# Two query products moved to other PSUM banks, the own squares summed on TensorE, and a later first score, in an eight-core streaming encoder step

**Trace summary.** One profiled execution on the slowest core, in us unless ns is written; L12 is line 12 of the kernel. 1 busy time (PEld: TensorE's weight loads), 2 busy tenths in 40 slices (PEclk: granted clock), 3 DMA queues, 4 the chain that ended last, 5 costly groups with the idle time before them and its releaser, 6 DMA issues.

```text
span 426.0 us, 7452 instructions; the slowest of 8 cores (422.9 to 426.0 us)
## 1 busy us (share of the span) xinstructions
PE 413.4 (97%) x2925; PEld 382.0 (90%) x2925; DVE 235.0 (55%) x512; ACT 180.9 (42%) x356; POOL 94.1 (22%) x164
## 2 busy tenths in 40 slices
PE   6999979999999999999999999999999999999997
PEld 6999979889789888878896788999999999999997
DVE  1467867987599889999789741533222222220000
ACT  2457654464349699699952347412100000000000
POOL 1011002111458888865413000000000000000000
PEclk9799989999999999999999999999999999999999
DMA  7999944401301300108999952778778888776882
GB/s 185 315 292 297 319 166 148 149 5 45 98 3 49 101 0 0 52 0 238 327 337 294 141 182 63 252 265 266 263 275 262 275 265 274 265 239 189 268 269 77
DMA packets 28489, 79.98 MB, mean 188 GB/s; under 512 B 4400, under 2 KB 10648, under 8 KB 28200
## 3 DMA queue, kind: packets, MB, share of 16 engines
q1 hardware_dynamic: 28456, 79.52, 60.3%
HBM read 76.59 MB, written 2.91 MB: 187 GB/s over the span
## 4 chain that ended last, share of the span: by engine, by line
PE 83%; DVE 10%; ACT 3%; issue 2%; DMA 2%; SPq 0%; DVEq 0%; ACTq 0%
PE ps L596 20%; PE ps L849 20%; PE ps L862 10%; PE ps L744 4%; PE ps L745 3%; PE ps L743 3%; PE ps L678 3%; PE ps L680 3%; PE ps L679 3%; PE ps L770 3%; PE ps L714 2%; DVE buf L1156 2%; DMA buf<-in_x 2%; PE ps L695 2%; PE ps L790 1%
## 5 line engine op out<-in xcount | busy, mean ns | idle before, releaser
L596 PEld LDWEIGHTS ps<-buf,buf 128*128 128x128 f32 x768 | 99.4, 190 | 4.8 <-issue 4.6
L596 PE MATMUL ps<-buf,buf 128*128 128x144 f32 (+1 forms) x768 | 100.8, 290 | 0.2 <-DVE buf L1475 0.2
L849 PE MATMUL ps<-buf,buf 128*128 128x144 f32 x704 | 86.6, 286 | 0.0
L849 PEld LDWEIGHTS ps<-buf,buf 128*128 128x128 f32 x704 | 86.4, 190 | 0.0
L678 PE MATMUL ps<-buf,buf 128*128 128x346 f32 (+1 forms) x120 | 41.6, 346 | 2.9 <-issue 2.3
L1291 DVE TENSOR_SCALAR_CACHE_REDUCE buf<-buf,buf 128x1024 uint8<-128x1024 f32 (+1 forms) x34 | 43.4, 1277 | 0.9
L862 PE MATMUL ps<-buf,buf 128*128 128x144 f32 x352 | 43.3, 286 | 0.0
L862 PEld LDWEIGHTS ps<-buf,buf 128*128 128x128 f32 x352 | 43.2, 190 | 0.0
L1038 ACT ACTIVATE buf<-buf,buf 128x1040 uint8<-128x1040 f32 x32 | 37.0, 1156 | 6.7 <-DVE buf L1313 3.4
L680 PE MATMUL ps<-buf,buf 128*128 128x346 f32 (+1 forms) x120 | 39.2, 327 | 0.0
L679 PE MATMUL ps<-buf,buf 128*128 128x346 f32 (+1 forms) x120 | 39.2, 326 | 0.0
(11 more groups left out here) (173 smaller groups left out, 568.5 us busy)
## 6 DMA issues: line engine op xcount, KB each, us to landing
buf<-in_w_main SPq DMA_DIRECT2D x92, 512.0 KB, 5.3
buf<-in_w_down SPq DMA_DIRECT2D x16, 512.0 KB, 6.4
buf<-in_w_kv SPq DMA_DIRECT2D x9, 512.0 KB, 8.4
buf<-in_x SPq DMA_DIRECT2D x8, 433.0 KB, 10.5
buf<-in_w_down SPq DMA_DIRECT2D x8, 384.0 KB, 4.6
buf<-in_cache_k SPq DMA_DIRECT2D x1, 2048.0 KB, 16.1
buf<-in_cache_v SPq DMA_DIRECT2D x1, 2048.0 KB, 21.7
bias_scr<-buf SPq DMA_DIRECT2D x1, 1536.0 KB, 6.0
```

The lines of the kernel that those rows point to most:

```text
L596: l = mm(dst, w[:, k0 + k], v, start=k == 0, stop=k == len(src) - 1)
L849: l = mm(dst, tile(step)[:, k], h2[:, k], start=k == 0, stop=k == KD - 1)
```

**Starting point.**

- time, median of 3 runs: 445.45 us (429.81 to 446.66)
- profiled execution, its own time: 427.78 us
- its span on the slowest core: 426.0 us (cores 422.9 to 426.0)
- TensorE busy in the span: 413.4 us (97%)
- VectorE, ScalarE, GpSimd busy: 55%, 42%, 22%
- TensorE busy, 50 to 55 / 55 to 60 / 80 to 90 us: 4.48 / 3.23 / 8.98 us
- granted TensorE clock, 10 to 20 / 50 to 55 / 55 to 60 / 60 to 65 us: 0.66 / 1.00 / 0.79 / 0.86
- DMA share, 10 to 20 / 20 to 30 / 30 to 40 us: 0.97 / 0.99 / 0.95

**Reference program.**

```python
def _layer(x, ...):
    h = _rmsnorm(x, norm_mix_g)
    q, k, v, iq, ik, iw, glu, ga, gc = jnp.split(h @ w_in, splits, axis=-1)
    q = _rmsnorm(q.reshape(B, T, N_HEADS, HEAD_DIM), q_norm_g)
    k = _rmsnorm(k.reshape(B, T, N_HEADS, HEAD_DIM), k_norm_g)
    ik = _rmsnorm(ik, idx_k_norm_g)
    ...
    idx_logits = jnp.einsum('bqhd,bsd->bqhs', iq, ikeys) * (IDX_DIM ** -0.5)
    score = jnp.einsum('bqhs,bqh->bqs', jax.nn.relu(idx_logits), iw)
    _, sel = lax.top_k(jnp.where(admissible, score, NEG), top_k)
    ...   # attention over the selected keys, with a relative bias
    ...   # convolution branch, gates, output product
    return x + (silu(h2 @ w_ffn_gate) * (h2 @ w_ffn_up)) @ w_ffn_down, ...
```

**Modification.** TensorE sums the squares of the eight own tiles itself in one PSUM sum, where VectorE added five and three tiles first; five idle products follow where there were four and six. Units 1 and 2 get banks 4 and 5, so that units 3, 4 and on take turns in three banks without them, and `norm`, which writes banks 4 to 6, waits until units 0 to 2 have been emptied. VectorE empties units 1 and 2 ahead of its last addition of squares. The score of head 0 stands before the last of the eight steps of its unit, where it stood before the fifth; heads 3 and 6 stay before the fifth.

```diff
-KEEP_AWAKE = (4, 6)
+KEEP_AWAKE = 5
...
+ASIDE_BANKS = {("unit", 1): 4, ("unit", 2): 5}
...
     for s in JOBS:
+        if s in ASIDE_BANKS:
+            bank[s], before[s] = ASIDE_BANKS[s], None
+            continue
         ring = RING - 1 if s[0] in ("unit", "ms") or s in [("value", t) for t in range(3)] else RING
...
             def norm_own():
 
                 pe.wait_ge(S("ones_made"), 3)
-                for e in range(2):
-                    pe.wait_ge(S("esq_summed"), e + 1)
-                    l = mm(bank(7, EXT), ones_d, esum[:, e], start=e == 0, stop=e == 1)
-                    if e:
-                        l.then_inc(S("own_ms_made"), 1)
-                    idle_work(KEEP_AWAKE[e])
+                for e, (k0, k1) in enumerate(X_PARTS):
+                    pe.wait_ge(S("esq_made"), e + 1)
+                    for k in range(k0, k1):
+                        l = mm(bank(7, EXT), ones_d, esq[:, k], start=k == 0, stop=k == KD - 1)
+                l.then_inc(S("own_ms_made"), 1)
+                idle_work(KEEP_AWAKE)
...
             def norm():
 
                 pe.wait_ge(S("xsq_summed"), KD - 1)
+                pe.wait_ge(S("q_made"), 4 * 3)
...
-                    if k == KD // 2 and h in INSIDE:
+                    if k == (KD // 2 if h else KD - 1) and h in INSIDE:
                         head_score(h)
...
-            for e, (k0, k1) in enumerate(X_PARTS):
-                dve.wait_ge(S("esq_made"), e + 1)
-                ve.tensor_reduce(esum[:, e], esq[:, k0:k1].rearrange("p k t -> p t k"), AX.X, ALU.add)\
-                    .then_inc(S("esq_summed"), 1)
...
                 if k == KD - 1:
+                    unit_done(1)
+                    unit_done(2)
                     add_squares()
...
             x_low(7)
-            unit_done(1)
-            unit_done(2)
             convolve(6)
```

More of the change, by code:

```diff
@@ L383, in build @@
         esq, o = place(KD * EXT, o).rearrange("p (k t) -> p k t", k=KD), o + KD * EXT
-        esum, o = place(2 * EXT, o).rearrange("p (e t) -> p e t", e=2), o + 352
+        o += 352
         ssum, o = place(T, o), o + T
```

**Forecast.** TensorE was taken to bound the kernel nearly everywhere, 97% busy. Gains of 1.0 us and some 0.4 us, 1.4 us together, from the median of 445.45 gave 444.0 us, range 427 to 447.

**Effect.** Change in run time: +0.73%.

The changed kernel is slower by 0.7%: ratio 1.0073 to the kernel before, 95% interval 1.0055 to 1.0092. Its median is 432.66 us over 6 runs (432.02 to 495.01), that of the kernel before over the same 6 rounds 437.63 us (429.21 to 495.86). Single executions of either kernel have a lower TensorE clock on one die and take up to 495 us; the ratio leaves them out, which is why it can stand above 1 while the medians stand the other way round. The profiled execution took 432.25 us, with a span of 430.5 us on core 3 (428.1 to 430.5 over the cores).

The account below looks back on a forecast made before the run.

Parts of the forecast that it names:

- the GLU products begin 1 to 3 us sooner: At the start, before the own sum of squares: the 2.9 us wait shrinks, products begin 1 to 3 us sooner, most not kept.
- The 0.4 us that the sum had for this: Smaller term of the predicted gain: some 0.4 us, added to 1.0 us for the wait before the first score.
- the bank's wait turns into one for the bias table: Unit 4's 2.3 us wait goes, but returns as about 3 us before the bias product, awaiting VectorE's table at about 61.8.
- this stage, from unit 4 to the first index score, gives 0 to 1 us: Unit 4 ends about 4 us sooner, the bias product starts at 61.9 instead of 62.55; net gain 0 to 1 us.
- the low clock behind the wait: After the wait of about 3 us before the bias product: "perhaps again" a low clock, with no size given.
- its rival: Longer wait before the bias product lowers the clock through the norm; last sum 2 us later, 446.5 us; slower 0.04.
- VectorE carries the chain from there to the first score: From 63.53 us up to the first score, VectorE, not TensorE, was said to carry the chain.
- the first score's wait is gained whole: TensorE's 1.0 us wait before the first score is filled by nine products of the same unit, all 1.0 us gained.

**Why the prediction was wrong.**

**Main cause.** TensorE goes from unit 4, the first product for the index key, over the bias product and the sums of squares of all frames to unit 5, the second product for the index key. The change made it wait 3.0 us ahead of the bias product, and behind that wait its clock stood at half rate for 12.5 us on the profiled core, through the sums of squares and half of unit 5. With idle products in that wait and nothing else altered, the clock stayed at full rate there, on seven of the eight cores, and the time went from 1.0073 to 0.9949 of the kernel before. The clock alone is thus worth some 1.2%, about 5 us; without its fall the change is a gain.

**The number.** The forecast was 444.0 us, 1.4 us faster; by the ratio of 1.0073 the kernel became about 3 us slower. That the median of 432.66 us lies within 427 to 447 says nothing for the forecast: the range was made to span the spread of the runs, 429.81 to 446.66 us, many times the change.

**That the GLU products begin 1 to 3 us sooner and most of it is not kept: right, but for what was kept.** With the reductions off VectorE the own sum of squares began, on the profiled cores, 1.10 us behind the landing of x instead of 2.82, and the GLU products began 2.2 us sooner in the median of the cores of one execution each, though later on the profiled one. By the last of the four query products nothing was left: its mean of squares ended at 53.5 to 55.6 us on the eight cores, and at 52.8 to 54.5 us before. The 0.4 us that the sum had for this was not found; what held the products up was not tried.

**That the bank's wait turns into one for the bias table: right.** The prediction put the table's end at 61.8 us, the product's start at 61.9 and the wait at about 3 us. They came at 61.9, 62.0 and 3.0. A step off the busy engine (VectorE's addition of squares, moved behind the emptying of unit 2) held up the next thing that TensorE needed, so the 3.5 us that unit 4 gained were waited away, but for 0.5 us.

**That this stage, from unit 4 to the first index score, gives 0 to 1 us: the step that failed.** The prediction named the low clock behind the wait as "perhaps" and put it at nothing in the sum. Only its rival had it, with a last sum of squares 2 us later. It came on all eight cores, and it cost 5.9 us on the profiled one. From the start of the bias product to the end of the last sum of squares took 9.47 us instead of 5.11, which is 4.36 us lost. From there to the mean of squares behind the unit with the first score, a point that every version passes, took 19.41 us, against 17.88 where the idle products kept the clock up, so unit 5 at half rate lost 1.53 us more. Over all eight cores the whole way, from the bias product to that mean of squares, took 27.5 to 28.8 us, against 22.8 on the seven cores where the filled wait kept the clock up, so 4.7 to 6.0 us were lost. The kernel before had itself shown that such a wait has a price: behind its 2.3 us wait the clock was at 0.79 and 0.86 in the next two windows of 5 us. A longer wait one step later, with the sums of squares behind it, belonged in the sum and not only in the rival. The Trainium skill, in TensorE: Matmul & The Clock Gate, section "Why this matters for your kernels", advises against long idle gaps between bursts of matmuls because the clock falls back to the lower rate. The traces here agree, with a granted clock of 0.50 from 65 to 70 us behind the 3.0 us gap, and 1.00 where the gap was filled. In the kernel before, a gap of 2.3 us was followed by a lower clock on six of the eight cores.

**That VectorE carries the chain from there to the first score: no longer.** In the changed kernel the stretch from the bias product to 100 us is TensorE's own work; VectorE waited 4.28 us for the last sum of squares. So what the clock cost there was not hidden behind VectorE: of the 4.5 us between the spans of the two profiles, 4.09 stand at the mean behind the first score.

**That the first score's wait is gained whole: right.** The kernel before took 19.14 us between the last sum of squares and the mean behind the first score, and 17.88 with the late score at full clock, which is 1.26 us for the 1.0 us wait and what stood beside it. With the own sums and the late score alone the kernel took 0.9971 of the time before, 1.2 us less; the prediction had 1.4 us for the two, and the traces put nearly all of it on the score: from the bias product to the mean behind it took 22.8 us on six of the eight cores, where it took 24.1 before.

**The balance.** From the bias product's start to the mean behind the first score, on the slowest cores: 0.54 us sooner at its start, 4.36 and 1.53 us lost to the clock, 1.26 us gained at the score: 4.09 us later, and the two chains show 86.80 and 90.89 us.

**The mending.** With VectorE's bias table made between the emptying of units 1 and 2, where VectorE stood idle for 1.56 us, TensorE did not wait for it, and the whole change took 0.9902 of the time before (0.9873 to 0.9931). That is some 0.5%, 2 us, below the kernel with the wait filled, though the two intervals just overlap. On core 2 the clock stayed at 1.00, and the mean behind the first score came at 82.46 us; with the wait filled it came at 84.92 us on the slowest core. Idle products saved the clock, but not the time of the wait itself. So the freed banks were worth having; the order of VectorE's work behind them was what spoilt them.

**What stays open.** In one further run of the changed kernel three cores had a mean clock of 0.996 and took 423.7 to 426.1 us, the other five 0.984 to 0.988 and 428.5 to 431.1 us. That fits a clock that fell on five of the cores only, but no trace of that run was taken, and what decides between them was not tried.

**What to carry to other kernels.**

When a wait of TensorE is removed, look for what its next step waits for, and move that work with it: a wait that is only carried down the line can come back longer, and in front of a worse stretch. Price a TensorE wait by the clock behind it as well as by its length; here a wait of 3.0 us cost 5.9 us behind it on the slowest core, and 4.7 to 6.0 us over the eight. Where the wait can't be removed, products of no use put into it are a cheap cure: 13 of them moved this kernel from 0.7% slower to 0.5% faster. Making the awaited table sooner did more, 1.0% faster.

**What the runs showed of the hardware that was not expected.**

The low clock outlasted the wait by far and not by the same time in each case. In the kernel before, after 2.3 us of waiting, the products of unit 4 ran slowly from 58.0 to 61.4 us on the profiled core; in the changed kernel everything from 62.0 to 74.5 us did, although TensorE waited nowhere in that stretch. What ran there first was the bias product, the index weights and the sums of squares.

Nor is the fall certain: in the same execution of the kernel before, with the same 2.3 us wait, core 5 kept a clock of 1.00 from 55 to 65 us, where core 2 had 0.83. And it does not need such a wait. With the wait filled by idle products the clock of core 5 fell to 0.50 at about 64 us, and with the bias table made early that of core 4 did at about 62 us, although TensorE had waited no more than 0.4 us at a time in the 5 us before. On both the fall came at the end of the 18 one-column products (128x1) of the sum of squares. Whether these products also kept the clock low in the changed kernel was not tried.

The start shows a gain that the times alone hide. From 10 to 15 us the clock was below 1.00 on six of eight cores in the kernel before and on four of eight with only the banks and the order of the emptying changed; in both VectorE adds the own squares first. In the four profiles in which TensorE sums them itself it was below 1.00 on one core of 32, the profiled core of the changed kernel. Why was not tried.
